# A decoder trunk on eight cores: value rows copied to a pair order and output weights cast in DRAM during the third feed-forward, three loads and two stores moved

**Profiler page.** The page is one execution under the profiler, slowest core; times in us unless marked ns, Lnnn a source line. Parts: engine busy times, 40 slices in busy tenths (PEclk is TensorE's granted clock), DMA queues, the critical chain, the costliest instruction groups (busy, mean ns, idle before and its releaser), DMA issues.

```text
span 3156.0 us, 55373 instructions; the slowest of 8 cores (3126.3 to 3156.0 us)
## 1 busy us (share of the span) xinstructions
PE 2860.3 (91%) x19524; PEld 1603.5 (51%) x19524; DVE 1360.6 (43%) x2405; ACT 1178.1 (37%) x1905; POOL 498.4 (16%) x663
## 2 busy tenths in 40 slices
PE   2999999799969999998789999998788788999997
PEld 1444666344434446664334456644566654444664
DVE  0123424566553235235412252377576556224426
ACT  1221321656554214215432143131478855322313
POOL 0011110011121101103531011045420011000000
PEclk9999999899989999999999999999899998999998
DMA  7767777355448978948679559463458842434661
GB/s 133 136 107 134 129 119 120 41 82 79 85 87 119 145 114 130 142 71 169 189 146 133 86 100 136 79 129 99 117 141 200 188 138 61 80 68 81 127 114 55
DMA packets 216618, 363.45 MB, mean 115 GB/s; under 512 B 83536, under 2 KB 140272, under 8 KB 216224
## 3 DMA queue, kind: packets, MB, share of 16 engines
q0 software_dynamic: 89472, 243.14, 49.5%
q1 hardware_dynamic: 117856, 105.83, 12.1%
q10 hardware_dynamic: 9024, 10.95, 1.2%
HBM read 545.44 MB, written 65.78 MB: 194 GB/s over the span
## 4 chain that ended last, share of the span: by engine, by line
PE 73%; DMA 9%; issue 5%; ACT 5%; DVE 4%; SPq 2%; POOL 1%; DVEq 0%; ACTq 0%; POOLq 0%
PE psF L967 19%; PE psF L972 18%; PE psF L999 15%; PE psF L2491 3%; PE psF L1021 2%; DMA k_fm<-k_out 2%; PE psF L1594 2%; DMA f_wup<-w_up 2%; PE psF L1522 1%; DMA x<-xin 1%; PE psF L3092 1%; DMA f_wdn<-w_dn 1%; PE psF L1413 1%; DMA qscr<-q_st 1%; PE psF L2829 1%
## 5 line engine op out<-in xcount | busy, mean ns | idle before, releaser
L967 PE MATMUL psF<-f_h,f_wup 128*128 128x512 bf16 (+2 forms) x3520 | 698.5, 341 | 32.3 <-DMA f_wup<-w_up 15.0
L972 PE MATMUL psF<-f_h,f_wup 128*128 128x512 bf16 (+2 forms) x3520 | 691.4, 340 | 2.8 <-DVE f_g L1182 2.8
L1182 DVE TENSOR_TENSOR f_g<-psF,f_sa 128x512 bf16<-128x512 f32 (+2 forms) x440 | 258.9, 589 | 904.1 <-PE psF L972 862.8
L999 PE MATMUL psF<-f_g,f_wdn 128*128 128x512 bf16 (+2 forms) x2992 | 541.8, 343 | 11.4 <-DVE f_g L1182 7.7
L1116 ACT ACTIVATE f_sa<-psF 128x512 f32<-128x512 f32 (+2 forms) x440 | 226.3, 515 | 835.4 <-PE psF L967 826.3
L967 PEld LDWEIGHTS psF<-f_h,f_wup 128*128 128x128 bf16 x3520 | 340.2, 98 | 307.2 <-issue 51.7
L972 PEld LDWEIGHTS psF<-f_h,f_wup 128*128 128x128 bf16 x3520 | 345.7, 98 | 277.5 <-issue 10.3
L999 PEld LDWEIGHTS psF<-f_g,f_wdn 128*128 128x128 bf16 x2992 | 290.6, 98 | 255.9 <-issue 16.5
L680 DVE SCALAR_TENSOR_TENSOR x<-psF,mods,x 128x512 f32<-128x512 f32 (+2 forms) x160 | 103.1, 644 | 381.7 <-PE psF L999 348.2
L656 ACT ACTIVATE f_zq<-x 128x512 f32<-128x512 f32 (+2 forms) x140 | 76.9, 549 | 448.9 <-DVE x L680 375.6
L887 POOL DMA_DIRECT2D f_wup<-w_up x176 | 94.2, 536 | 801.8 <-PE psF L972 739.0
(11 more groups left out here) (310 smaller groups left out, 3357.3 us busy)
## 6 DMA issues: line engine op xcount, KB each, us to landing
f_wup<-w_up POOLq DMA_DIRECT2D x176, 512.0 KB, 8.6
f_wdn<-w_dn POOLq DMA_DIRECT2D x64, 704.0 KB, 8.4
ada_w<-w_ada POOLq DMA_DIRECT2D x64, 512.0 KB, 7.1
qscr<-q_st SPq DMA_DIRECT2D x96, 128.0 KB
x<-xin SPq DMA_DIRECT2D x4, 2048.0 KB
g_w<-w_in_v POOLq DMA_DIRECT2D x8, 1024.0 KB, 10.6
g_w<-w_in_r POOLq DMA_DIRECT2D x8, 1024.0 KB, 10.1
g_w<-w_outa POOLq DMA_DIRECT2D x8, 1024.0 KB, 10.3
```

The source lines that it names most:

```text
L967: m = e.matmul(pa, lhsT=wt[:, 0, k, :], rhs=f_h[:, k, lo - h0:lo - h0 + n], start=(k == 0), stop=(k == KC - 1))
L972: m = e.matmul(pu, lhsT=wt[:, 1, k, :], rhs=f_h[:, k, lo - h0:lo - h0 + n], start=(k == 0), stop=(k == KC - 1))
L999: m = e.matmul(Y, lhsT=f_wdn[w % 2][:, kk, :], rhs=f_g[:, kk, lo - h0:lo - h0 + n], start=(kk == 0), stop=(kk == NJ - 1))
L1182: e.tensor_tensor(out=f_g[:, j, lo - h0:lo - h0 + n], in0=bank(2 + u % 2, n), in1=f_sa[u % 2][:, 0:n], op=ALU.mult).then_inc(v_g, 1)
```

**Old kernel.**

| | us |
|---|---|
| time, median of 3 runs | 3140.66 (3139.86 to 3140.88) |
| the profiled execution, its own time | 3157.86 |
| its span (core 5, the slowest; cores 3126.3 to 3156.0) | 3156.0 |
| TensorE busy with matmuls | 2860.3 (91%) |
| chain that ended last: PE / DMA / issue / ACT / DVE / SP queue | 73 / 9 / 5 / 5 / 4 / 2% |
| K/V projection stage | about 1456 to 1616 |
| feed-forward 2 | about 1624 to 2084 |
| attention | about 2235 to 2525 |

**Computes.**

```python
def trunk(x, c, positions, gla_states, k_past, v_past, p):
    for l in range(DEPTH):
        if l == N_A_LAYERS:                       # shared K/V, once
            k_rows, v_rows = jnp.split(modulate(x, kv_shift, kv_scale) @ p['w_kv'], 2, axis=-1)
            k_rows = rope(k_rows.reshape(B, T, DIL_HEADS, DIL_HD), positions)
            v_rows = v_rows.reshape(B, T, DIL_HEADS, DIL_HD)
            ...
        y = swiglu(modulate(x, sh1, sc1), p['w_ffn1_up'][l], p['w_ffn1_down'][l])
        x = post_norm(x, FFN_RES * y, g1, ...)
        h = modulate(x, sh2, sc2)
        y = gla_mixer(h, ...) if l < N_A_LAYERS else dilated_mixer(h, positions, k_ctx, v_ctx, w_q, w_out, ...)
        x = post_norm(x, y, g2, ...)
        y = swiglu(modulate(x, sh3, sc3), p['w_ffn2_up'][l], p['w_ffn2_down'][l])
        x = post_norm(x, FFN_RES * y, g3, ...)
```

**Modification.** The first half of the K/V weights is requested inside feed-forward 1's last down loop (at its columns 2 and 4) instead of behind it. In the K/V stage the scratch stores of keys go from SyncE's queue to ScalarE's, and those of values from GpSimd's queue to SyncE's. In feed-forward 2, GpSimd's queue also casts the eight slices of the output weights into a DRAM tensor `owb`, and SyncE's queue copies `vscr`, DRAM to DRAM, into `vpr`, one tensor per pair of heads, at up steps 5, 9, 13 and 17 of each half. Attention's value loads read `vpr`, and the dilation-4 part and the dilation-16 part become one transfer each with long rows, so that a pair has 3 transfers and not 6. The output weights come from `owb` on SyncE's queue during attention's second half instead of from the f32 tensor on GpSimd's queue, and the second key load with its wait for stored queries goes from ScalarE's program to SyncE's.

```diff
--- before.py
+++ after.py
@@ -277,6 +277,8 @@
     cbk = nc.dram_tensor("cbk", [4, 4, 128, 1792], BF16, kind="Internal").ap()
     cbv = nc.dram_tensor("cbv", [4, 4, 128, 1792], BF16, kind="Internal").ap()
     kscr = nc.dram_tensor("kscr", [KC, 128, T], BF16, kind="Internal").ap()
+    owb = nc.dram_tensor("owb", [128, KC, 1024], BF16, kind="Internal").ap()
+    vpr = nc.dram_tensor("vpr", [KC, NT, 192], BF16, kind="Internal").ap()
     vscr = nc.dram_tensor("vscr", [NT, 1536], BF16, kind="Internal").ap()
     qscr = nc.dram_tensor("qscr", [4, KC, 128, 1536], BF16, kind="Internal").ap()
     st_s = dout("st_s", [4, 128, 4, 256])
@@ -904,6 +906,9 @@
                 pool_ada(e, f, hi, j)
                 if f == 2 and j >= 4 and j < 20:
                     pool_precast(e, 16 * hi + j - 4)
+                elif f == 2 and j in (2, 3, 20, 21):
+                    k = 4 * hi + (2, 3, 20, 21).index(j)
+                    e.dma_start(out=owb[:, k], in_=w_ob_d[:, k]).then_inc(d_ccw, 16)
             for c in range(KC):
                 i = wdn_no(f, hi, c)
                 if (f, hi) == (3, 1) and c >= 2:
@@ -926,6 +931,8 @@
                     pool_ada_w(e, ADA_DN.get((f, c)))
                 if f == 0 and hi == 1:
                     pool_gla_early(e, c)
+                elif f == 1 and hi == 1:
+                    pool_kv_early(e, c)
 
     def pool_ffn_enter(e, f, j):
 
@@ -2154,13 +2161,14 @@
         dve_gla_sres(e)
         dve_ln_stats(e, GLA_LI, T, 16)
 
-    def pool_kv_early(e):
-        e.wait_ge(p_upu, UP[1, 1, NJ - 1, 1718] + 1)
-        e.dma_start(out=k_wk[0], in_=w_kv_d[:, :, 0:512]).then_inc(d_wk[0], 16)
-        e.dma_start(out=k_wv[0], in_=w_kv_d[:, :, 1024:1536]).then_inc(d_wv[0], 16)
+    def pool_kv_early(e, c):
+        if c == 2:
+            e.wait_ge(p_upu, UP[1, 1, NJ - 1, 1718] + 1)
+            e.dma_start(out=k_wk[0], in_=w_kv_d[:, :, 0:512]).then_inc(d_wk[0], 16)
+        elif c == 4:
+            e.dma_start(out=k_wv[0], in_=w_kv_d[:, :, 1024:1536]).then_inc(d_wv[0], 16)
 
     def pool_kv(e):
-        pool_kv_early(e)
         e.wait_ge(p_y, RES[2, DN_END, KC - 1] + 1)
         e.dma_start(out=k_wk[1], in_=w_kv_d[:, :, 512:1024]).then_inc(d_wk[1], 16)
         e.dma_start(out=k_wv[1], in_=w_kv_d[:, :, 1536:2048]).then_inc(d_wv[1], 16)
@@ -2199,6 +2207,8 @@
         vi_ = k_vo[vi % 4][0:nt]
         vo = k_vst[vi % 4][0:nt]
         e.tensor_copy(out=mk(vo, [vo.ap[0], (192, 4), (128, 2), (1, 64)]), in_=mk(vi_, [vi_.ap[0], (128, 4), (64, 2), (1, 64)])).then_inc(g_vb, 1)
+
+    def sp_kv_vscr(e, vi):
         lo, nt, hb = KV_V[vi]
         e.wait_ge(g_vb, vi + 1)
         vs = k_vst[vi % 4][0:nt]
@@ -2218,8 +2228,8 @@
                 e.dma_start(out=k_fm[:, :, T:NT], in_=ks_f).then_inc(d_y, 16)
             sp_kv_kout(e, 2 * r)
             sp_kv_kout(e, 2 * r + 1)
-            sp_kv_kscr(e, 2 * r)
-            sp_kv_kscr(e, 2 * r + 1)
+            for vi in KV_R[r]:
+                sp_kv_vscr(e, vi)
 
     def vscr_rows(lo, nt, hb):
 
@@ -2238,7 +2248,7 @@
         e.wait_ge(g_ko, o + 1)
         e.dma_start(out=k_fm[:, 2 * m + i % 2, lo:lo + 512], in_=k_out[i % 4]).then_inc(d_kout[i % 4], 16)
 
-    def sp_kv_kscr(e, i):
+    def act_kv_kscr(e, i):
         m, lo, o = k_half(i)
         e.wait_ge(a_kb, i + 1)
         row = (m * 256 + i % 2 * 32) * T + lo
@@ -2325,6 +2335,7 @@
                 act_kv_vo(e, vi)
                 if n < 2:
                     act_kv_kb(e, 2 * r + n)
+                    act_kv_kscr(e, 2 * r + n)
             if r == KUT:
                 e.wait_ge(g_ko, 2 * KUT + 2)
                 e.activation(out=ks_b, in_=ks_f, func=AF.Identity).then_inc(a_ks, 1)
@@ -2439,6 +2450,15 @@
         o = int(qscr.offset) + ((lo // 512 * KC + 2 * m) * 128 + i % 2 * 32) * 1536 + g * 512
         return bass.AP(qscr.tensor, o, [[64 * 1536, 4], [1536, 32], [1, 512]])
 
+    def sp_vdup(e):
+
+        for s, n in zip(d_vscr, (9, 9, 8, 8)):
+            e.wait_ge(s, 16 * n)
+        for c in range(KC):
+            e.wait_ge(p_upu, UP[2, c // 4, 5 + c % 4 * 4, UP_TILES[c // 4][-1][0]] + 1)
+            src = bass.AP(vscr.tensor, int(vscr.offset) + c * 192, [[1536, NT], [1, 192]])
+            e.dma_start(out=vpr[c], in_=src).then_inc(d_vscr[0], 16)
+
     def sp_q(e):
         e.wait_ge(p_stat, STAT[3, T, KC - 1] + 1)
         e.wait_ge(d_rope, 64)
@@ -2635,10 +2655,6 @@
     def pool_att(e):
         for p in range(NQ1, NQP):
             pool_q_pair(e, p)
-        e.wait_ge(d_ccw, 16 + 512)
-        for k in range(KC):
-            e.wait_ge(p_vv, NSET // 2 + 8 + 10 * k)
-            e.dma_start(out=o_w[:, k], in_=w_ob_d[:, k]).then_inc(d_ccw, 16)
         for j in range(NSJ):
             pool_smp(e, j)
             if j in (12, 13):
@@ -2672,21 +2688,22 @@
     def dma_vload(e, pi, part):
 
         vt = t_v(pi)
-        o = int(vscr.offset) + pi % 8 * 192
+        o = int(vpr.offset) + pi % 8 * NT * 192
         if pi < 8:
             t0, n0, b0, n1, n2 = 0, 8, 0, 2, 8
         else:
             t0, n0, b0, n1, n2 = 7, 9, 1, 3, 16
+        i0 = n0 + 4 * n1
         if part == 0:
-            src = bass.AP(vscr.tensor, o + t0 * 128 * 1536, [[1536, 128], [128 * 1536, n0], [1, 192]])
+            src = bass.AP(vpr.tensor, o + t0 * 128 * 192, [[192, 128], [128 * 192, n0], [1, 192]])
             e.dma_start(out=vt[:, 0:n0, :], in_=src).then_inc(d_vpm[pi % 2], 16)
-            for r in range(4):
-                src = bass.AP(vscr.tensor, o + (b0 * 512 + r) * 1536, [[4 * 1536, 128], [512 * 1536, n1], [1, 192]])
-                e.dma_start(out=vt[:, n0 + r * n1:n0 + (r + 1) * n1, :], in_=src).then_inc(d_vpm[pi % 2], 16)
+            src = bass.AP(vpr.tensor, o + b0 * 512 * 192, [[4 * 192, 128], [512 * 192, n1], [1, 4 * 192]])
+            dst = vt[:, n0:i0, :]
+            e.dma_start(out=mk(dst, [dst.ap[0], (4 * 192, n1), (1, 4 * 192)]), in_=src).then_inc(d_vpm[pi % 2], 16)
         else:
-            i0 = n0 + 4 * n1
-            src = bass.AP(vscr.tensor, o, [[n2 * 1536, 128], [1536, n2], [1, 192]])
-            e.dma_start(out=vt[:, i0:i0 + n2, :], in_=src).then_inc(d_vpm[pi % 2], 16)
+            src = bass.AP(vpr.tensor, o, [[n2 * 192, 128], [1, n2 * 192]])
+            dst = vt[:, i0:i0 + n2, :]
+            e.dma_start(out=mk(dst, [dst.ap[0], (1, n2 * 192)]), in_=src).then_inc(d_vpm[pi % 2], 16)
 
     def sp_smp_load(e, j):
 
@@ -2722,6 +2739,9 @@
         for b in range(2):
             e.wait_ge(p_s, b + 1)
             dma_qload16(e, 2, b, d_qz[2 + b])
+        for s, n in qst_sem[4:]:
+            e.wait_ge(s, n + 16 * 12)
+        dma_kload(e, 1)
         for st in range(NSTEP):
             pi = st // 4
             e.wait_ge(p_s, set_no(st, 2 if st < 62 else 1) + 1)
@@ -2752,8 +2772,13 @@
                 if st == (QSPAN * (p - NQ1) + QSPAN + 2) // 3:
                     sp_q_store(e, p)
             if st == 50:
-                e.wait_ge(d_ccw, 16 + 512)
                 sp_smp_load(e, 0)
+            if st >= 36 and st % 3 == 0 and st < 60:
+                k = st // 3 - 12
+                if k == 0:
+                    e.wait_ge(d_ccw, 16 + 512 + 128)
+                    e.wait_ge(p_vv, NSET // 2 + 8)
+                e.dma_start(out=o_w[:, k], in_=owb[:, k]).then_inc(d_kout[0], 16)
             if st == 36:
                 e.wait_ge(p_vv, NSET // 2)
                 for hh in range(2):
@@ -2772,7 +2797,7 @@
                 b.insert(0, (0, 128, 4 * w - 1, (0, 8)))
             return [(o, n, 0, t - 7 * hf, cols(K, t * 128, [(1, 128)]), q[0], [q0, (1, q[1])]) for o, n, t, q in b]
         ws = (w, w - 1) if w > 0 else (w,)
-        return [(i * 512 + s * 128, 128, 1, (9 + 3 * s + wk - 1 if hf else 8 + 2 * s + wk), cols(K, wk * 512 + s, [(4, 128)]), s * 128, [(1, 128)]) for i, wk in enumerate(ws) for s in range(4)]
+        return [(i * 512 + s * 128, 128, 1, (9 + 4 * (wk - 1) + s if hf else 8 + 4 * wk + s), cols(K, wk * 512 + s, [(4, 128)]), s * 128, [(1, 128)]) for i, wk in enumerate(ws) for s in range(4)]
 
     def att_cols(st, j):
 
@@ -2834,7 +2859,7 @@
         c, w, hh = att_step(st)
         pi, hs = st // 4, st // 2
         if st % 4 == 0 and j == 0:
-            e.wait_ge(d_vpm[pi % 2], 96 * (pi // 2 + 1))
+            e.wait_ge(d_vpm[pi % 2], 48 * (pi // 2 + 1))
         if n == 0:
             e.wait_ge(v_qt1, NQ1 - 1)
             e.wait_ge(v_qt2, NQ1 - 1)
@@ -2868,6 +2893,7 @@
         e.wait_ge(v_qt2, NQ0)
         e.wait_ge(p_qsw, 1)
         dma_kload(e, 0)
+        e.wait_ge(d_vscr[0], 144 + 128)
         for part in range(2):
             dma_vload(e, 0, part)
         e.wait_ge(p_qp, 1 + NQ0 + 6)
@@ -2879,9 +2905,6 @@
             dma_qload(e, st)
             if st < 2:
                 dma_qload16(e, 1, st, d_qz[st])
-        for s, n in qst_sem[4:]:
-            e.wait_ge(s, n + 16 * 12)
-        dma_kload(e, 1)
 
     def act_att(e):
         act_att_first(e)
@@ -3070,7 +3093,7 @@
 
     def pe_out(e):
         li = ATT_LI
```

(3 more changed lines are left out.)

**Effect.** The edit cost 1.7% of the run time.

The kernel got slower. The ratio to the kernel before is 1.0172, with a 95% interval of 1.0136 to 1.0209: two runs took 3191.55 and 3201.36 us, against a median of 3140.77 us before. In two more runs (3491.13 and 3504.28 us) the cores of one die ran at a lower granted clock, and they are left out. The profiled execution is the one of 3201.36 us.

The account below looks back on a forecast made before the run. TensorE was taken to bound the kernel, with the change acting where it idles: gains of 7, 11, 8 and 6 us, together 32, less 20 us for the copies, net 12 us gained: 3129 us, range 3106 to 3154.

Parts of the forecast that it names:

- K/V stage: K/V stage: SyncE's key stores no longer behind ScalarE's casts, GpSimd issues no stores; half of 22 idle TensorE microseconds, 11 gained.
- The copies: Feed-forward 2: 6.3 MB of copies need 48 us of all DMA engines; what is not hidden shows in full, 20 us lost.
- free share: Feed-forward 2's two up phases: about 250 us at 6 to 7 in a hundred free holds 17 us of the copies.
- buffering: Feed-forward 2: three buffers of up weights hide some more of the copies in each half; no size stated.
- The strongest way to the other side: Feed-forward 2: short rows take engines at twice the price, up weights come late at every copy; 50 us lost, about 3159 us.
- K/V weights early: Ahead of K/V stage: TensorE's 8.7 us wait for value weights goes, less 2 us for delayed down weights; 7 us gained.
- Key load off ScalarE: Attention's start: ScalarE no longer stands before queries are stored, TensorE's longest wait of 9.8 us for it goes; 8 us gained.
- Value loads: Attention: value loads hold TensorE 6.9 us; fewer and longer packets take most of it, 6 us gained.
- The weight casts: Casts of the output weights in feed-forward 2: they add little to the cost; no size stated.

**Why the prediction was wrong.**

**The main cause.** The change lost 54 us (1.72% of 3141) by two edits. With the values' scratch stores on SyncE's queue the kernel takes 1.0172 of the time before, with them alone put back on GpSimd's queue 1.0049: 39 us. With the eight DRAM copies it takes 1.0172, without them 1.0087: 27 us, of which the forecast had 20. With the copies out and both kinds of scratch stores put back, what is left of the change is faster than the kernel before, 0.9971. (The parts add up to more than 54 because that rest is a gain.)

**K/V stage, forecast 11 us gained. This is the step that failed, and in its sign.** It said that SyncE's key stores would no longer stand behind ScalarE's casts, that GpSimd would be relieved of its stores, and that half of 22 idle microseconds would come back, since "the bytes stay". The bytes stayed, but 6 MB of them moved from the software queue to a hardware one. The stage took 15.9 us longer (164.7 against 148.8, mean of four cores), and TensorE then stood 12.0 us at the next stage's first gated product on core 5, against 2.8 before. With the value stores alone put back the stage took 149.6 us, and there was no such wait.

The relief for GpSimd did come: its 33.1 us of waits for stores of keys were gone. But it then waited 98.0 us for ScalarE, against 7.1 (core 5). ScalarE had become the limit of the stage, and the traces point to its issuing of stores. The 34 issues of the value output, which no one touched, took it 38 us in the mean of eight cores and 13 before, and the key stores that it now issues 23 more. With the value stores back these were 24 and 21 us. ScalarE evicts the values between those issues, and TensorE's wait for the evictions went from 19 to 36 us, and back to 24. The trace of before held the warning: on core 5 SyncE's stores of keys to the output took a median of 1784 ns to issue, and landed 12.5 us later, where ScalarE's stores of the same size took 338 ns and landed in 7.5. The change took 32 stores of 128 KB off SyncE's queue and put 34 of 192 KB on it, so that queue was hardly relieved (133 us of issues before, 115 after). With no scratch stores on it, its issues took 24 us.

Why the issues back up is not shown. The DMA engines as a whole were not full in that stage. Core 5, 1456 to 1600 us, before and after (stretch, its length, busy us of TensorE, its weight loads, VectorE, ScalarE and GpSimd, then clock, DMA share, GB/s):

```profile
1456.00:1600.00 144.00, 121.19 (x580) 52.20 (x578) 66.44 (x82) 79.33 (x111) 82.30 (x99) 0.95 0.71 190
```

```profile
1456.00:1600.00 144.00, 105.92 (x485) 43.40 (x484) 54.30 (x78) 70.22 (x95) 51.62 (x58) 0.91 0.58 166
```

The value stores also stand behind the stores of keys in SyncE's program now; no run separates that order from the choice of queue. The Trainium skill, "DMA: Bandwidth & Descriptors", section "Issuing engines are not separate DMA queues", says that transfers started by any engine run on the same 16 engines, and that issuing from several saves only the sequencer's time. The trace agrees that they are shared: in feed-forward 2 the copies' queue took 12.8% of the engines and the weights' queue fell from 94.0 to 86.4% (core 5, 1680 to 1765 us). But here where 34 stores are issued was worth 39 us, and the issues that grew dearer were also those of another engine.

**The copies, forecast 20 us lost.** The mechanism was right and the size somewhat small. The prediction priced 6.3 MB at the 133 GB/s of the busy stretch, 48 us of all engines, took off 17 us of free share and, by its sum, 11 for buffering, and was left with 20. Feed-forward 2 is 28.7 us shorter without the copies when the stores are moved, and 24.4 us shorter when they are not. The price itself was a little high: from 1680 to 2019 us on core 5 the copies' queue took 9.1% of the engines for 4.63 MB, which makes 42 us for all 6.3 MB, an estimate. So what was mis-sized is what hides it: 28 us were taken off, and by these figures only 13 to 18 were hidden. Which of the two, free share or buffers, gave less is not shown. The queues from 1680 to 1765 us on core 5 (packets, MB, share), before and then after:

```profile
q0 software_dynamic: 3137, 11.21, 94.0%
```

```profile
q0 software_dynamic: 2942, 10.06, 86.4%
q1 hardware_dynamic: 3484, 1.33, 12.8%
```

The DMA engines went from 0.94 to 1.00 busy there and moved 135 in place of 133 GB/s: what the copies took, the weights lost. TensorE's waits for up weights add up to 21.8 us on core 5; the granted clock is also a little lower (0.98 in that stretch, 1.00 before).

**The strongest way to the other side, forecast 50 us by short rows at twice the price.** The time it gave, 3159 us, was too low, and its cause is refuted. In rows of 1536 bytes the copies cost no less (1.0194, waits of 35.1 us on core 5 against 21.8), and neither did they in packets of 25 KB (1.0180, 30.0 us). The Trainium skill, "DMA: Bandwidth & Descriptors", section "Specifications", gives 512 bytes as the least size for full rate. In this kernel rows of 384 bytes were not dearer than rows of 1536 (9.1% of the engines for 4.63 and for 4.77 MB), so the measurement decides against that rule here. The same page of the Trainium skill, section "Queues, rings and completion order", says that each engine takes turns between its queues packet by packet. Rows of 1536 bytes held the weights up more than rows of 384, as longer turns would, but packets of 25 KB less than rows of 1536, so the runs bear this out in part only, and none isolates it.

**K/V weights early, forecast 7 us gained.** The forecast went by TensorE's 8.7 us wait for them on core 5, less 2 us. That wait is gone, but it was core 5's own: three cores had 1.7 to 2.1 us of it and four had none. With the copies out and all scratch stores back, the K/V stage takes 144.6 us against 148.8, and begins at the same time: 4 us.

**Key load off ScalarE, forecast 8 us.** ScalarE was no longer to stand before stored queries at the start of attention. That was right. The stretch from the first query matmul to the first attention product that is not of dilation 16 is 8.8 us shorter, and 8.6 to 10.1 us shorter in every variant, with or without the copies; TensorE's 9.8 us wait in it is gone.

**Value loads, forecast 6 us by fewer and longer packets.** The kind was right, the size at the upper end. With the copies attention takes 3.2 us less than without them when the stores are moved, and 6.4 us less when they are not. That is all that the copies buy, against 24 to 29 us.

**The weight casts, forecast "little".** With the copies out and the stores back, feed-forward 2 is 3.6 us longer than before, and no other edit is left in it. Little is what they cost.

Together: the forecast had 32 us gained and 20 lost. In the profiled executions the queries and attention gained 17 us, where 14 were forecast. The K/V stage with its weights lost 16, where 18 were to be gained. Feed-forward 2 lost 41, where 20 were forecast, and with the value stores alone put back it took 16 us less. The miss is first of all the value stores.

**What to carry to other kernels.**

A transfer that is moved to another queue is not free because its bytes stay: read the issue and landing times of everything that already sits on the hardware queues of that stage. Here SyncE's stores of keys took 1.8 us each to issue before the change. With the value stores there in place of the key scratch stores, and these on ScalarE, ScalarE's issues slowed too, and its evictions with them. An engine that both issues stores and evicts results is the one to watch. A preparing copy beside a weight stream at a DMA share of 0.94 costs the larger part of its own transfer time, here 24 to 29 of about 42 us, which is four to nine times what the loads gained; whether it pays in a stage whose DMA share has room was not tried.

**What the runs showed of the hardware that was not expected.**

Issuing the same store on ScalarE's queue became slower because of stores that another engine issues on another hardware queue, while the DMA engines were less busy than before (0.58 against 0.71, core 5). With the value scratch stores on SyncE's queue its median issue was 362 to 890 ns over the eight cores and its median landing 12.1 to 13.7 us. With them on the software queue, and the other stores where they were, it was 339 to 349 ns and 6.8 to 9.0 us.

DRAM-to-DRAM copies disturbed a weight stream no less as their rows grew: TensorE waited 21.8 us for weights at 384 bytes, 35.1 at 1536 bytes and 30.0 at about 25 KB (core 5, one profiled execution each; 18 to 28, 31 to 42 and 26 to 32 us over the eight cores).
